# Moving the gate row's partition sums into attention A, and the head-norm gain scaling from VectorE to ScalarE

### Which function is being tuned?

```python
mod = silu(c) @ w_ada + b_ada                      # (1, 3 * 1024)
shift, scale, gate = split(mod, 3)
h = rmsnorm(x, norm_gain) * (1 + scale) + shift
qa, ka, va, ga, qb, kb, vb, gb = split(h @ w_in)
qa, ka, qb, kb = each: rope(rmsnorm over 64 columns of a head, times its gain)
ya = windowed attention (+-128 tokens) of 8 heads with a sink        # attention A
yb = rmsnorm(softmax1(qb kb) vb - lambda * softmax2(qb kb) vb)       # attention B, 4 heads
y = concat([ya * silu(ga), yb * silu(gb)]) @ w_out
out = x + gate * y
```

### What does the change do?

The gain scaling moves from VectorE to ScalarE, behind block 5 as before. On TensorE the first partition sum moves from before `values_b(3)` to where the second one was, and the second to two heads later. ScalarE's copies move accordingly, and `y_sq` goes to another place in SBUF, since `gate_in` may still be in use when it is written.

```diff
-        y_sq = at(188, "y_sq", [P, CW])
+        y_sq = at(180, "y_sq", [P, CW])
...
             gate_b(3, 4)
-            sum_gate(0)
             values_b(3)
             for n in range(HA + 2):
                 if n == 2:
                     gate_b(4, 7)
+                    sum_gate(0)
+                    gate_b(7, 8)
+                if n == 4:
                     sum_gate(1)
-                    gate_b(7, 8)
...
+            def scale_gains():
+
+                act.wait_ge(gains_in, 16)
+                pair = param("gain").rearrange("p (a b d) -> p a b d", a=2, b=2)
+                swapped = param("gain_swapped").rearrange("p (a b d) -> p a b d", a=2, b=2)
+                halves = param("gain_swapped").rearrange("p (a e d) -> p a e d", a=4, e=2)
+                act.activation(pair[:, :, 0, :], pair[:, :, 0, :], ACT.Copy, scale=HD ** -0.5).then_inc(gains, 1)
+                act.activation(swapped[:, :, 0, :], swapped[:, :, 0, :], ACT.Copy, scale=HD ** -0.5).then_inc(gains, 1)
+                act.wait_ge(gains, 2)
+                act.activation(halves[:, :, 0, :], halves[:, :, 0, :], ACT.Copy, scale=-1.0).then_inc(gains, 1)
...
                 if k in second_half:
                     squares(1, second_half[k])
+                if k == 5:
+                    scale_gains()
...
             high_pa(1)
-            copy_gate(0)
             act.wait_ge(y_ms, 1)
...
             sinks(0)
-            copy_gate(1)
+            copy_gate(0)
             act.wait_ge(gb_done, 1)
...
             weights_a(5)
+            copy_gate(1)
             high_pa(4)
...
-                if k == 5:
-
-                    dve.wait_ge(gains_in, 16)
-                    pair = param("gain").rearrange("p (a b d) -> p a b d", a=2, b=2)
-                    swapped = param("gain_swapped").rearrange("p (a b d) -> p a b d", a=2, b=2)
-                    halves = param("gain_swapped").rearrange("p (a e d) -> p a e d", a=4, e=2)
-                    dve.tensor_scalar(pair[:, :, 0, :], pair[:, :, 0, :], HD ** -0.5, None, ALU.mult).then_inc(gains, 1)
-                    dve.tensor_scalar(swapped[:, :, 0, :], swapped[:, :, 0, :], HD ** -0.5, None, ALU.mult
-                                      ).then_inc(gains, 1)
-                    dve.wait_ge(gains, 2)
-                    dve.tensor_scalar(halves[:, :, 0, :], halves[:, :, 0, :], -1.0, None, ALU.mult).then_inc(gains, 1)
```

### What does the profiler show before the change?

The page is one execution under the profiler, slowest core; times in us unless marked ns, Lnnn a source line. Parts: engine busy times, 40 slices in busy tenths (PEclk is TensorE's granted clock), DMA queues, the critical chain, the costliest instruction groups (busy, mean ns, idle before and its releaser), DMA issues.

```text
span 245.1 us, 2677 instructions; the slowest of 8 cores (236.0 to 245.1 us)
## 1 busy us (share of the span) xinstructions
PE 212.4 (87%) x943; PEld 157.3 (64%) x943; DVE 160.0 (65%) x241; ACT 91.7 (37%) x162; POOL 135.6 (55%) x124
## 2 busy tenths in 40 slices
PE   0687959888499499999999999997998985999994
PEld 0547747666278179988888758653576653668663
DVE  1337999999985999999757203207677770548504
ACT  2444241824256146224322101116336641686100
POOL 0866799476699551297967887434047974020000
PEclk9997788999859769999999999997999997999999
DMA  3999896999900000200008228499932249000002
GB/s 58 310 338 337 215 312 204 274 332 285 345 29 3 0 0 0 89 0 0 0 0 342 88 86 249 179 332 302 325 158 86 88 134 381 0 3 0 0 0 86
DMA packets 8222, 36.58 MB, mean 149 GB/s; under 512 B 1169, under 2 KB 1809, under 8 KB 6290
## 3 DMA queue, kind: packets, MB, share of 16 engines
q1 hardware_dynamic: 8210, 36.42, 45.6%
HBM read 35.89 MB, written 0.52 MB: 149 GB/s over the span
## 4 chain that ended last, share of the span: by engine, by line
PE 55%; DMA 19%; POOL 11%; DVE 10%; ACT 1%; issue 1%; SPq 1%; POOLq 0%; DVEq 0%; ACTq 0%
DMA gate_in<-in_w_gate 11%; PE ps L407 9%; PE ps L408 8%; PE ps L409 8%; PE ps L649 6%; DMA ada_raw<-in_ada 5%; PE ps L575 4%; DMA xt<-in_x_t 3%; POOL gate_row L1451 3%; PE ps L487 3%; PE ps L413 2%; POOL wk L1347 2%; POOL gate_in L1448 2%; POOL wv L1347 2%; DVE x_sq L1128 2%; PE ps L512 2%
## 5 line engine op out<-in xcount | busy, mean ns | idle before, releaser
L1448 POOL TENSOR_TENSOR gate_in<-gate_in,small 128x512 f32<-128x512 f32 x16 | 17.6, 1103 | 19.3 <-DMA gate_in<-in_w_gate 19.3
L407 PE MATMUL ps<-wk,h_a 128*128 128x512 f32 x32 | 15.2, 476 | 10.6 <-DVE h_a L1038 9.0
L1451 POOL TENSOR_TENSOR gate_row<-gate_row,gate_in 128x512 f32<-128x512 f32 x16 | 21.6, 1349 | 1.2
L1347 POOL TENSOR_TENSOR wk<-w_raw,wk 128x512 fp32r<-128x512 f32 x8 | 12.9, 1616 | 15.4 <-ACT wk L733 15.2
L1027 DVE SCALAR_TENSOR_TENSOR xt<-xt,small,r_x 128x512 f32<-128x512 f32 (+1 forms) x17 | 18.9, 1123 | 0.6 <-ACT r_x L804 0.5
L746 ACT ACTIVATE h_a<-xt,small 128x512 fp32r<-128x512 f32 (+1 forms) x9 | 6.1, 675 | 27.9 <-DVE small L1017 24.8
L407 PEld LDWEIGHTS ps<-wk,h_a 128*128 128x128 f32 x32 | 6.9, 216 | 14.2 <-DVE h_a L1038 11.2
L1347 POOL TENSOR_TENSOR wv<-w_raw,wv 128x512 fp32r<-128x512 f32 x8 | 15.3, 1913 | 0.0
L407 PE MATMUL ps<-wv,h_a 128*128 128x512 f32 x32 | 15.1, 471 | 0.0
L409 PE MATMUL ps<-wk,h_a 128*128 128x512 f32 x32 | 14.4, 451 | 0.0
L408 PE MATMUL ps<-wk,h_a 128*128 128x512 f32 x32 | 14.4, 451 | 0.0
(11 more groups left out here) (225 smaller groups left out, 613.4 us busy)
## 6 DMA issues: line engine op xcount, KB each, us to landing
ada_raw<-in_ada SPq DMA_DIRECT2D x6, 1024.0 KB, 10.2
xt<-in_x_t SPq DMA_DIRECT2D x8, 512.0 KB, 9.4
w_raw<-in_w_kv SPq DMA_DIRECT2D x8, 512.0 KB, 7.3
gate_in<-in_w_gate SPq DMA_DIRECT2D x16, 256.0 KB, 3.3
ada_third<-in_ada SPq DMA_DIRECT2D x2, 1024.0 KB, 11.8
w_qb<-in_w_own SPq DMA_DIRECT2D x1, 2048.0 KB, 9.6
w_qa<-in_w_own SPq DMA_DIRECT2D x1, 2048.0 KB, 9.6
w_ga<-in_w_own SPq DMA_DIRECT2D x1, 2048.0 KB, 10.5
```

What stands on the lines that cost most here:

```text
L407: pe.matmul(o, h_of(slot, 0, k), w[:, k, 0, 0:n], start=(k == 0), stop=False)
L1347: pool.tensor_tensor(place[:, k, 1, :], w_raw[:, k % 2, half * CW:(half + 1) * CW], place[:, k, 0, :].bitcast(F32), ALU.subtract).then_inc ...
L1448: pool.tensor_tensor(gate_in[:, n % 2, :], gate_in[:, n % 2, :], silu_c[:, n // 2:n // 2 + 1].broadcast_to([P, CW]), ALU.mult).then_inc(ga ...
L1451: pool.tensor_tensor(gate_row[:, half], gate_row[:, half], gate_in[:, n % 2, :], ALU.add).then_inc(gate_sum, 1)
```

### What were the times without the change?

| | |
|---|---|
| time, median of 2 runs | 249.3 us (247.21 to 251.4) |
| profiled execution, its own time | 246.94 us |
| profiled execution, span of the slowest core (6) | 245.1 us |
| spans of the eight cores | 236.0 to 245.1 us |
| mean granted TensorE clock, by core | 0.923 to 0.971 |
| busy on core 6: TensorE, VectorE, ScalarE, GpSimd | 212.4, 160.0, 91.7, 135.6 us |
| chain that ended last: TensorE, DMA, GpSimd, VectorE | 55%, 19%, 11%, 10% |

### What happened to the run time?

The kernel now needs 3.1% less time.

The kernel after the change takes 239.9 us (median of 11 runs, 237.72 to 252.34); beside it the kernel before took 250.26 us (median of 10, 245.7 to 257.88). The medians hold every execution, some of them disturbed, while the ratio is over undisturbed ones, so it is not the quotient of the two: 0.9694, with a 95% interval of 0.9643 to 0.9745, or 3.1% faster, about 7.6 us of 249. The profiled execution took 239.62 us, its slowest core (now core 4) spans 237.8 us, and the spans lie between 232.5 and 237.8 us where they had lain between 236.0 and 245.1.

A forecast was written before the change was run, and what follows sets the result against it. TensorE was taken to bound most of the kernel; 5 us from the k loop and 5 us from attention B's end, 10 us off an undisturbed 247 to 249, gave 238.5 us, range 233 to 244.

The forecast's parts named there:

- two gains of 5 us each: K loop and attention B's end, where TensorE stands still: 5 us saved at each, 10 us in sum.
- That term: Attention B's end: values_b(3) starts 4.9 us earlier, 0.8 us comes back later, the avoided half clock gives 0.8; 5 us.
- the 5 us for the k loop: K loop: 4.8 us of gain operations leave VectorE, shortening TensorE's wait for the low half of h; 5 us taken.
- 3.3 us that would come back: K loop: of the 4.8 us, the next block's sum starts some 3.3 us earlier, near 61 instead of 64.4.
- the clock behind the wait: K loop: with TensorE's wait gone, the granted clock, 0.5 to 0.8 behind it, should hold.
- a shorter wait before the product that spreads the roots of the second half: TensorE at L468, after the k loop: its 3.4 us wait should shrink.
- as priced: ScalarE in the k loop: the gain operations fall into a 6 us idle stretch, about 1 us, off the path.
- The loss that I had priced: K loop: last modulation weights, issued at 51.5 us, land 9.2 us later, so not all 4.8 us come back.
- GpSimd's 4.6 us operation on the A weights: After the k loop: GpSimd's low part of the A weights (4.6 us) now meets VectorE's work on the second half.
- the rival that I had set against the forecast: Strongest way to no change, after k loop and at the end: 2 us left of each part, 245 us; within 2%: 0.11.
- That the gains add: K loop and attention B's end: TensorE has no slack behind either place, so the gains sum to 10 us.

### Why was the prediction right in time and wrong in one of its two terms?

I forecast 238.5 us (233 to 244) as two gains of 5 us each, one from moving the sums over the gate row, one from taking the gains off VectorE, which were to add. Measured were 239.9 us and 3.1% (interval 2.6% to 3.6%). The time came within 1.4 us of the forecast, but the gain was 7.6 us by the ratio and not 10: one of the two terms was nearly empty, and the range was wide enough to hold that.

**The main cause is the gate row.** Before, TensorE stood in front of the first partition sum until GpSimd had added the last of 16 gate blocks: 1.2 to 6.2 us by core, 3.28 us on the slowest, and on six of eight cores the clock fell behind it. With the sums moved alone the kernel took 0.9846 of before (0.9749 to 0.9943), and from the first scores product to the end the mean core took 74.2 us instead of 79.2, the same as with the whole change. With the sums left in place and GpSimd's last four blocks left out, it took 73.5 us and 0.9737. Windows of TensorE on core 6, before and after:

```profile
200.00:205.00 5.00, 1.85 (x6) 1.00 0.98 364
205.00:210.00 5.00, 4.87 (x22) 0.66 0.50 211
```

```profile
200.00:205.00 5.00, 5.00 (x21) 1.00 1.03 409
205.00:210.00 5.00, 5.00 (x27) 1.00 0.18 75
```

That term, 5 us from a wait of 3.3 us plus the order of the work and the clock, was sized right: 5.0 us on the mean core, 5.9 us on core 6, from whose rows it was worked out. GpSimd's last gate addition ends as late after the first scores as before (about 40.9 us on core 6); TensorE now has about 8 us of other work to put ahead of the sums. The margin is thin on one core: on core 2 that addition ends at 204.23 us and the first sum starts at 204.42.

**The step that failed is the 5 us for the k loop.** I took it from 3.3 us that would come back, the clock behind the wait, and a shorter wait before the product that spreads the roots of the second half over the partitions (3.4 us before). With the gains on ScalarE alone the kernel took 0.9975 of before (0.9923 to 1.0026), 0.6 us of 249. VectorE was spared 4.8 us (58.79 to 63.60 us on core 6), ScalarE paid 0.9 us, as priced, and TensorE's block 6 did start at 63.47 instead of 66.32 us. The rest was lost at three places, none of which I had priced. The loss that I had priced, the landing of the last modulation block, is not among them:

1. VectorE itself. After the change its operations on block 7 stand beside GpSimd's instead of behind them. The timeline of VectorE after, core 6:

```profile
59.53 2.19 DVE L1008 SCALAR_TENSOR_TENSOR ada_raw<-ada_raw,silu_rows 128x1024 f32<-128x1024 f32 x1
...
61.65 1.76 DVE L1052 SCALAR_TENSOR_TENSOR h_a<-xt,small,h_a 128x512 fp32r<-128x512 f32 x1
...
63.52 3.24 DVE L1022 SCALAR_TENSOR_TENSOR ada_raw<-ada_raw,silu_rows 128x1024 f32<-128x1024 f32 x1
...
66.69 1.77 DVE L1041 SCALAR_TENSOR_TENSOR xt<-xt,small,r_x 128x512 f32<-128x512 f32 x1
```

The same operations before, core 6:

```profile
64.39 1.21 DVE L994 SCALAR_TENSOR_TENSOR ada_raw<-ada_raw,silu_rows 128x1024 f32<-128x1024 f32 x1
...
65.53 0.74 DVE L1038 SCALAR_TENSOR_TENSOR h_a<-xt,small,h_a 128x512 fp32r<-128x512 f32 x1
...
66.38 2.11 DVE L1008 SCALAR_TENSOR_TENSOR ada_raw<-ada_raw,silu_rows 128x1024 f32<-128x1024 f32 x1
```

The first two took 1.21 and 0.74 us before: 2.0 us of the 4.8 are gone ahead of block 6, and another 1.1 us with the third (2.11 before). I had forecast 1.5 us lost to the landing of the last block; it landed at 59.50 us, after 8.0 us instead of 9.2, and the sum started at 59.53. So the landing cost nothing here (on the other cores at most 0.3 us), and something else cost more.

2. TensorE's clock. The single wait of 3.6 us for block 6, with half clock behind it, becomes waits of 0.8, 1.7 and 1.1 us, and the half clock comes behind those. Windows of TensorE after, core 6:

```profile
69.00:72.00 3.00, 1.76 (x8) 1.00 0.01 3
72.00:75.00 3.00, 1.89 (x15) 1.00 0.02 5
75.00:78.00 3.00, 3.00 (x13) 0.66 0.00 0
78.00:81.00 3.00, 3.00 (x9) 0.77 0.00 0
```

From the product of the second half's squares to the one that spreads the roots it takes 4.5 to 5.3 us on the five cores with these waits, where 3.9 are enough at full clock. So 1.8 us of lead at the former are 0.7 us at the latter. With GpSimd's large operation cut to an eighth, the gains on ScalarE instead of VectorE still brought the low half of the second h only 0.2 us forward on core 5 and 0.5 us on the mean core, which shows that the lead is lost ahead of it.

3. GpSimd's 4.6 us operation on the A weights, which I had named and not priced. It ended 82.86 us into core 6 both before and after, and the VectorE operation with two SBUF inputs that meets it ends just behind it: before, the product that writes the diagonal of the second half's roots; after, the first scaling of the second half. VectorE and GpSimd, before and then after, core 6:

```profile
78.48 4.93 DVE L1128 TENSOR_TENSOR x_sq<-cst,small 128x512 f32<-128x512 f32 x1
```

```profile
78.30 4.56 POOL L1419 TENSOR_TENSOR wkva_lo<-wkva_raw,wkva_hi 128x2048 fp32r<-128x2048 f32 x1
```

```profile
76.15 0.80 DVE L1131 TENSOR_TENSOR x_sq<-cst,small 128x512 f32<-128x512 f32 x1
...
80.90 2.51 DVE L1041 SCALAR_TENSOR_TENSOR xt<-xt,small,r_x 128x512 f32<-128x512 f32 x1 [1.57 <-ACT r_x L818]
```

```profile
78.30 4.56 POOL L1422 TENSOR_TENSOR wkva_lo<-wkva_raw,wkva_hi 128x2048 fp32r<-128x2048 f32 x1
```

On three cores before, among them the two slowest, the diagonal was held out, TensorE waited 3.3 to 3.4 us for it, and the path from block 1 to the first scores took 130.6 to 130.7 us. On core 6 it now comes ahead of the operation, and the path takes 127.9 us; on the one core where it is still held out, 129.1. On three more cores before, the scaling was held out instead, 2.7 us where 0.75 are enough, TensorE waited 2.6 to 2.7 us for the head norms of A with half clock behind, and the path took 128.3 to 128.4 us: that is the state in which seven of the eight cores now are, at 127.7 to 128.0. The last two had been the quickest, 126.6 and 127.4 us: their clock fell between the two products of place 2, the scaling came late enough to take only 1.1 us, and there was no such wait for the head norms. So the change shortens the slow paths by up to 2.8 us and lengthens the quickest, which leaves 0.8 us on the mean core.

Place 3 takes the lead even where place 2 does not. With the gains on ScalarE alone, one core (core 0) had the same waits of 1.7 and 1.1 us and kept the full clock; VectorE reached the scaling 45.9 us behind block 1, 1.6 us sooner than on core 6 after the change, and there it was held out:

```profile
80.95 4.14 DVE L1040 SCALAR_TENSOR_TENSOR xt<-xt,small,r_x 128x512 f32<-128x512 f32 x1
```

The low half of the second h began at 55.2 us as on the other cores, and the first scores came at 128.7 us. With GpSimd's operation cut to an eighth the first scores came 3.6 us sooner, with the gains on VectorE 3.0 us sooner: it costs this kernel more than the gains did.

The Trainium skill, page SBUF — State Buffer, section Who interferes with whom, says that a VectorE instruction with two SBUF inputs contends with a GpSimd one that reads SBUF, and that the loser is blocked for the whole instruction, while a reduction never is. The trace agrees: 4.93 us for a 128x512 product that otherwise takes 0.69, ended with GpSimd's, and 2.45 us for four reductions whether or not GpSimd works beside them. The same page has copies and scalings by a constant take the shared ports in some modes. Whether the three gain operations did is not shown: they took 1.31 to 2.30 us each for 128x128 beside GpSimd, where a later scaling of 128x128 takes 0.44 to 1.06 us by core, but no run here sets the two apart.

Of the rival that I had set against the forecast, that TensorE runs ahead only to wait for VectorE's second half and for GpSimd, and that the time saved at the end turns into waits for ScalarE's softmax, the first half came true and the second did not: the stretch that holds the moved sums kept its 5.0 us.

**That the gains add** was assumed, from TensorE having no slack behind either place. The parts alone give 0.9846 times 0.9975, or 0.982, and together 0.9694. Part of that is plain: the time is that of the slowest core, and with the sums alone moved it was one with a 4.91 us diagonal, whose span is 3.5 us longer than the next. The gains part makes the first stretch of such a core 1.6 to 1.8 us shorter, which the wait for the gate row hides as long as that decides which core is slowest. The product of the two ratios is uncertain by about 1.1% (an estimate from their intervals), so how much of the last 1.3% is real stays open.

### What carries over to other kernels?

A product that only waits for a slow engine's last result belongs behind whatever else can run; count the wait and the clock that falls behind it. Before pricing time taken off VectorE, look at what GpSimd does in the freed time: operations with two SBUF inputs that drew level with GpSimd's took up to 2.7 times as long (3.24 us for 1.21) or waited out a large one. When all cores share one program, look at each core's waits for states that only some of them are in, since the slowest one is the time.

### What I had not expected of the hardware

Half clock came behind short waits, and the length of the waits did not decide it alone. After the change it came on core 6 behind waits of 1.7 and 1.1 us with work of 2.3 us at full clock between them; with the gains alone on ScalarE, one core had the same two waits and kept the full clock. Before the change, behind the wait for the gate row, it came after 2.28 us on one core and after 2.59 us on another, and not after 2.29 us on a third. And a 4.6 us GpSimd operation splits the cores of one chip into groups: before the change VectorE's diagonal started within 1.0 us of the same place on all eight, counted from block 1, and took 0.69 us where it came just ahead of the operation and 4.9 us where it came just behind its start.
